# Weights of the four early modulation groups: loads without waits, into four separate buffers

## What was changed

The four early groups get a buffer each: group 0 keeps `ada`, groups 1 and 3 use the part of `z` that x does not fill (and `row` for the second half of group 3), group 2 uses `zpool`. Their loads have no waits, and each group has a semaphore of its own; TensorE waits once for both halves of a group. The first two loads of `win` come after the four groups instead of after the third. The counts of the late groups start from zero again. Since there are four more semaphores, GpSimd clears those of the projection phase at the start of the scan phase. The bytes moved and the arithmetic are the same.

```diff
+    HALF = HK * 512
+    spare = z[:].rearrange("p m c -> p (m c)")[:, NT * D:NZ * NTOK]
+
+    def half_of(flat):
+        return flat.rearrange("p (k c) -> p k c", k=HK)
+
+    zp = zpool[:].rearrange("p g c -> p (g c)")
+    early = ((ada[:, 0], ada[:, 1]),
+             (half_of(spare[:, 0:HALF]), half_of(spare[:, HALF:2 * HALF])),
+             (half_of(zp[:, 0:HALF]), half_of(zp[:, HALF:2 * HALF])),
+             (half_of(spare[:, 2 * HALF:3 * HALF]), half_of(row[:].rearrange("p b r c -> p (b r c)"))))
...
+    early_in = [sem(f"early_in{j}") for j in range(4)]
...
+    keep["spent"] = range(const_in.num, acc_zero.num + 1)
...
+        def load_early(j):
+            for h in range(2):
+                eng.dma_start(early[j][h], ada_v[h, :, :, j * 512:(j + 1) * 512]).then_inc(early_in[j], 16)
+
         def load_ada(j):
             for h in range(2):
-                if not isinstance(j, int) or j > 0:
-                    eng.wait_ge(ada_used, 2 * j - 1 + h)
-                if h == 0 and (not isinstance(j, int) or j >= NEARLY):
-
+                eng.wait_ge(ada_used, 2 * j - 1 + h)
+                if h == 0:
                     eng.dma_start(ada_b[0:1], io["ada_b"][ds(j * 512, 512)].unsqueeze(0)).then_inc(ada_in[0], 16)
                 eng.dma_start(ada[:, h], ada_v[h, :, :, ds(j * 512, 512)]).then_inc(ada_in[h], 16)
...
         eng.dma_start(cst[:], io["consts"]).then_inc(const_in, 16)
-        load_ada(0)
+        load_early(0)
         load_x(1)
         load_x(2)
         for j in range(1, NEARLY):
-            load_ada(j)
-            if j == 2:
-                for n in range(2):
-                    load_win(n)
+            load_early(j)
+        for n in range(2):
+            load_win(n)
...
             for h in range(2):
-                eng.wait_ge(ada_in[h], (i + NEARLY + 1) * 16 if h else i * 32 + (NEARLY + 2) * 16)
+                eng.wait_ge(ada_in[h], i * 16 + 16 if h else i * 32 + 32)
...
         def modulate(j):
 
+            eng.wait_ge(early_in[j], 32)
             for h in range(2):
-                eng.wait_ge(ada_in[h], 16 * (j + 1))
                 if h == 0 and j > 0:
                     eng.wait_ge(row_sb, j)
                 for k in range(HK):
-                    ins = eng.matmul(ps_row[k * CG:(k + 1) * CG], silu_c[:, h * HK + k], ada[:, h, k], start=h == 0, stop=h == 1,
+                    ins = eng.matmul(ps_row[k * CG:(k + 1) * CG], silu_c[:, h * HK + k], early[j][h][:, k], start=h == 0, stop=h == 1,
                                      skip_group_check=True)
                 ins.then_inc(ada_used, 1)
...
+        eng.sem_clear(keep["spent"])
         for c in range(3):
             kd(0, c)
```

More of the change, by code:

```diff
@@ L163, in project_phase @@
     ps_row, ps_mod = banks[6], banks[7]
+    cnt_in = sem("cnt_in")
     const_in = sem("const_in")
@@ L194, in project_phase @@
     pw_in = sem("pw_in")
-    cnt_in = sem("cnt_in")
     pool_chain = sem("pool_chain")
```

## The program it belongs to

```python
mod = jnp.einsum('bd,de->be', jax.nn.silu(cvec), ada_w) + ada_b      # ada_w: 1024 x 6144
sh1, sc1, gt1, sh2, sc2, gt2 = jnp.split(mod[:, None, :], N_MOD, axis=-1)
h = rms_norm(x, norm1) * (1.0 + sc1) + sh1
p = h @ w_in
...
m = jnp.concatenate([y_rwkv, y_pool.astype(y_rwkv.dtype)], axis=-1) @ w_out
x = x + gt1 * m
h = rms_norm(x, norm2) * (1.0 + sc2) + sh2
x = x + gt2 * expert_choice_ffn(h, w_router, w1, w3, w2)
```

## Where the time went without the edit

| | |
|---|---|
| median of 3 runs | 2974.24 us (2972.33 to 2977.69) |
| profiled execution, span | 2979.7 us |
| PE busy | 2687.4 us (90%) |
| DVE busy | 1165.6 us (39%) |
| ACT busy | 578.1 us (19%) |
| POOL busy | 567.3 us (19%) |
| PE busy from 0 to 64 us | 30.67 us |
| PE busy from 64 to 393 us (projections) | 314.28 us |

### Profiler output for the unedited kernel

How to read it: one execution, slowest core, us unless ns; L and a number is a source line. 1 busy time by engine, 2 the same in 40 slices (tenths; PEclk the granted TensorE clock), 3 DMA queues, 4 the chain that set the end, 5 groups by cost and what they waited for, 6 DMA issues and landing times. The chain is left out here.

```text
span 2979.7 us, 70758 instructions
## 1 busy us (share of the span) xinstructions
PE 2687.4 (90%) x30644; PEld 2394.4 (80%) x30644; DVE 1165.6 (39%) x3009; ACT 578.1 (19%) x1471; POOL 567.3 (19%) x569
## 2 busy tenths in 40 slices
PE   5998948787889988949999999999999999999991
PEld 3555528787778864429999999999999999999991
DVE  1498655555655452333222322133213321332125
ACT  4000144344443322310100010001000100010002
POOL 0693034444444330000000000000000000000003
PEclk7999969999999999969999999999999999999995
DMA  5522200000001004037768776877687777777753
GB/s 208 175 93 85 102 23 7 3 7 3 4 6 39 5 4 188 28 118 296 290 242 316 280 263 246 317 270 269 250 297 269 270 269 277 275 279 270 260 213 135
DMA packets 235232, 517.66 MB, mean 174 GB/s; under 512 B 9849, under 2 KB 42873, under 8 KB 234930
## 3 DMA queue, kind: packets, MB, share of 16 engines
q1 hardware_dynamic: 224402, 483.14, 43.9%
q0 software_dynamic: 8176, 21.83, 3.0%
q10 hardware_dynamic: 2480, 10.06, 0.8%
HBM read 488.68 MB, written 26.33 MB: 173 GB/s over the span
## 5 line engine op out<-in xcount | busy, mean ns | idle before, releaser
L2323 PE MATMUL ps_h<-xT,w1c 128*128 128x144 f32 x4096 | 547.1, 287 | 1.3 <-ACT xT L2129 1.3
L2323 PE MATMUL ps_h<-xT,w3c 128*128 128x144 f32 x4096 | 544.2, 286 | 0.0
L2323 PEld LDWEIGHTS ps_h<-xT,w1c 128*128 128x128 f32 x4096 | 520.4, 191 | 1.7 <-ACT xT L2129 1.7
L2323 PEld LDWEIGHTS ps_h<-xT,w3c 128*128 128x128 f32 x4096 | 519.8, 190 | 0.0
L2333 PE MATMUL ps_ye<-he,w2c 128*128 128x144 f32 x4096 | 512.3, 286 | 0.0
L2333 PEld LDWEIGHTS ps_ye<-he,w2c 128*128 128x128 f32 x4096 | 505.9, 190 | 0.0
L2278 DVE TENSOR_TENSOR u<-ps_h,sig 128x144 f32<-128x144 f32 x256 | 78.7, 307 | 888.7 <-ACT sig L2160 888.7
L572 PE MATMUL front_bank<-wide,win 128*128 128x384 f32 x912 | 299.6, 491 | 2.0 <-DVE wide L455 2.0
L2160 ACT ACTIVATE sig<-ps_h 128x144 f32<-128x144 f32 x256 | 74.5, 291 | 1065.6 <-PE ps_h L2323 1065.6
L572 PEld LDWEIGHTS front_bank<-wide,win 128*128 128x128 f32 x912 | 174.2, 192 | 129.4 <-issue 6.1
L2191 POOL DMA_INDIRECT acc<-ys,idx_s x16 | 25.8, 1616 | 1002.8 <-ACT ye_p L2149 871.9
(11 more groups left out here) (284 smaller groups left out, 3006.4 us busy)
## 6 DMA issues: line engine op xcount, KB each, us to landing
w1c<-in_w SPq DMA_DIRECT2D x64, 2048.0 KB, 8.1
w3c<-in_w SPq DMA_DIRECT2D x64, 2048.0 KB, 13.0
w2c<-in_w SPq DMA_DIRECT2D x64, 2048.0 KB, 13.2
ada<-in_ada_w SPq DMA_DIRECT2D x24, 1024.0 KB, 9.1
prow<-probsT ACTq DMA_DIRECT2D x17, 576.0 KB, 7.1
win<-in_w_in SPq DMA_DIRECT2D x19, 512.0 KB, 4.0
z<-in_x_all SPq DMA_DIRECT2D x3, 1536.0 KB, 17.0
acc<-zero SPq DMA_DIRECT2D x9, 512.0 KB, 6.5
```

The source lines that it names most:

```text
L2323: ins = eng.matmul(ps_h[g % 2][:, off:off + SLOTS], w[:, b, k, f * P:(f + 1) * P], xT[:, k], start=(k == 0), stop=(k == KT - 1))
```

## A guess before measuring

From about 40 us to the first projection, loads of groups 2 and 3 bound the kernel; 11.3 us from the groups and about 1 us from the clock made about 12 us less: 2962.5 us, range 2957 to 2969 us.

## Timing with the edit

Run time stayed within half a per cent, down by 0.34%.

The changed kernel took 2967.22 us (median of 5 runs, 2962.25 to 2968.87) against 2974.24 us; the ratio is 0.9966, 95% interval 0.9954 to 0.9978, which is 10.1 us less with an interval of 6.5 to 13.7 us. The span of the profiled execution is 2965.4 us. PE is busy for 2679.5 us (90%), DVE 1166.4 us, ACT 578.1 us, POOL 567.3 us.

What follows compares the result with a forecast made beforehand.

Steps and rivals of the forecast that it cites:

- The mechanism: Before the first projection, TensorE idles for loads of groups 2 and 3 issued only after buffer use; the change removes these waits.
- the step on the clock: In the first projection, a clock holding with fewer waits may give back about 1 us; otherwise total gain near 8.5 us.
- all that the front saves reaches the end: Behind the first projection TensorE runs almost without gaps, so time saved before it shortens the whole kernel equally.
- Group by group: Before the first projection, groups 2 and 3 take 3.75 us each, ending at 49.45 us, 11.3 us less.
- The loads are in time: Groups 2, 3 and two win tiles, 5.2 MB at 403 GB/s, start shortly after 28 us and land by about 42 us.
- hidden main cause: Rival in the front: the clock staying at 1.00 carries most of the 11.8 us gain, 8 or more; no chance given.
- The other side: Early weights delay x's last group by up to 13 us, ending near 2976 us; chance of slower by over 0.2%: 0.02.
- The clearing of the semaphores: At the start of the scan phase, it falls into a long idle time of GpSimd and costs nothing.

## Looking back

### Why the prediction was right, and what it had too high

The time moved the way that was forecast and lies in the range (2957 to 2969 us); the point, 2962.5 us, was 4.7 us too low. The mechanism held as forecast for the waits and for groups 2 and 3; the step on the clock missed, and so in part did the step that all that the front saves reaches the end.

**The main cause** is that the loads of groups 2 and 3 no longer wait for TensorE to free a buffer. In the kernel before each of these loads began only after a matmul had used the half before it, and took 5 to 8 us to land, so the groups ended 9 us apart (ScalarE copied their rows at 40.25, 49.25 and 58.20 us):

```profile
39.33 1.23 SPq L228 DMA_DIRECT2D ada<-in_ada_w  x2
...
45.59 3.96 SPq L228 DMA_DIRECT2D ada<-in_ada_w  x2
...
49.25 0.60 ACT L328 ACTIVATE mod_row<-front_bank 128x512 f32<-128x512 f32 x1 [8.40 <-PE front_bank L520]
...
56.14 1.93 PE L520 MATMUL front_bank<-ada,silu_c 128*32 128x512 f32 x8 [0.72 <-DMA ada<-in_ada_w]
...
58.20 0.60 ACT L328 ACTIVATE mod_row<-front_bank 128x512 f32<-128x512 f32 x1 [8.36 <-PE front_bank L520]
```

None of them could start before 39.33 us, although the DMA engines moved only 63 GB/s from 28 to 32 us and 4 GB/s from 36 to 40 us; from 42 to 54 us they were full (296 to 405 GB/s). In the changed kernel the same weights are moved in that empty time, at 381 to 388 GB/s from 28 to 40 us. Without the waits the groups follow each other after 3.69 us, the first projection starts 11.82 us earlier in the traces (50.91 against 62.73), and the kernel is 10.1 us faster (interval 6.5 to 13.7). With only these waits put back into the changed kernel the first projection started at 65.42 us and the ratio to the kernel before was 1.0009. That kernel loses more in the front than the kernel before, because it also waits for both halves of a group at once. With only the place of the win loads changed in the kernel before, the way from group 1 to the projection shrank by 1.57 us of 11.39 us. That leaves 9.82 us for the loads without waits, with what follows from them: about 1.7 us of it is the clock, which held at 1.00 once the waits were gone. From the start of the last weights' second half to the projection it took 6.59 us at 0.50 in the kernel before (56.14 to 62.73 us) and 4.89 us at 1.00 in the changed one (46.02 to 50.91 us).

**Group by group.** I had written 3.75 us for one group with its data at hand and an end of the last turned row at 49.45 us, 11.3 us less than before. The trace shows 3.69 us and 48.89 us, 11.83 us less, of which 0.43 us is an earlier start of group 1 (37.77 against 38.20 us), which no load explains: that part is luck. The term was right because it was taken from a row of group 1 in the kernel before, where the data was already there and the clock at full speed.

**The loads are in time.** Forecast: groups 2 and 3 and the two win tiles all in by about 42 us, at 403 GB/s. In the changed kernel no matmul of a group waited for a DMA. The last half of group 3 landed at 41.9 us (issued at 26.10 us, 15.8 us to landing), 3.2 us before TensorE turned to it at 45.14 us; the first win tile followed at 43.5 us, since the DMA moved only 299 GB/s from 40 to 42 us (151 from 42 to 44 us, 6 from 44 to 46 us). So the 403 GB/s were too much for win, which cost nothing, as the first projection began at 50.91 us. With win loaded ahead of group 3, without waits, the last half of group 3 landed 3.5 us later, TensorE waited 0.16 us for it, and the slack was gone.

**The clock.** I expected it to hold with fewer waits and to give back about 1 us in the first projection. It held in the groups (1.00 from 40 to 50 us, where it had been 0.50 from 46 us on), but it fell as the projection began (0.69 from 50 to 54 us, 0.50 from 52 to 54 us), after a stretch from 40 to 50 us in which TensorE was busy for 6.87 us of 10. The first projection took 17.51 us, as before (17.36). This step missed, by 1 us. With matmuls put into the idle times of the changed kernel the clock stayed at 1.00 and that projection took 16.28 us, 1.23 us less: the price was about right, but fewer waits were not enough to earn it. And the clock was no hidden main cause: with such matmuls in the kernel before, which held it at 1.00 through the waits, the last group's weights still came at 56.00 us. From there to the projection it took 1.68 us less, and from group 1 to the projection only 0.63 us less.

**"What the front saves reaches the end."** Nearly so. Of 11.82 us, 0.15 us went in the first projection and 0.65 us in the others, so the scan phase starts 11.02 us earlier (382.69 against 393.71 us). Most of the 0.65 us is one wait, at the only place in the projections where TensorE waits long for VectorE's modulation sums: 9.05 us in the changed kernel, 8.52 before. Of the kernel before:

```profile
231.30 1.87 PE L530 MATMUL front_bank<-mod_sum,front_ones 128*1 128x512 f32 x4 [8.52 <-DVE mod_sum L495]
```

and of the changed kernel:

```profile
220.15 1.87 PE L545 MATMUL front_bank<-mod_sum,front_ones 128*1 128x512 f32 x4 [9.05 <-DVE mod_sum L510]
```

In seven profiled executions this wait was 8.35 to 9.17 us, with 8.35 in a kernel with the change and 9.12 in one without it, so no run ties it to the change. Behind that, the scan phase takes 721.9 to 725.8 us in the seven, without order in it.

So 11.0 us is what the change saves up to the scan phase, against the 12 us of the forecast: 11.4 us from group 1 to the projection, where 11.3 us were forecast; 0.43 us by the earlier start of group 1, which is luck; nothing in place of the 1 us of the clock; and 0.80 us lost in the projections, where nothing was forecast to be lost. The measured ratio (10.1 us less, 6.5 to 13.7 us) contains the 11.0 us, and so does that of the changed kernel with only the order of the loads put back (0.9962, 11.3 us). Most of the 4.7 us between point and median is thus not explained by a step: 3.1 us of it lie between the 10.1 us of the ratio and the 7.0 us between the two medians. The kernel before itself had medians of 2974.24, 2977.45 and 2978.77 us in three sets of runs, and the forecast started from the lowest of them.

**The other side did not come.** I had priced that the early weights, queued at once, share the DMA engines with x's last group and delay it by up to 13 us. The load of that group landed at 24.1 us in the changed kernel (issued at 6.11 us, 18.0 us to landing) and at 24.3 us in the one before (issued at 6.51 us, 17.8 us), though up to 4 MB had been issued behind it by then. ScalarE began its squares of that group at 24.14 and 24.34 us. This agrees with what the Trainium skill says in DMA: Bandwidth & Descriptors, section Queues, rings and completion order: each DMA engine takes the descriptors of one ring in their order. Here the loads issued on the same queue behind x took nothing from it that could be measured.

**The clearing of the semaphores** costs nothing that can be seen: GpSimd's first work of the scan phase starts 12.95 us after the first load of that phase in both kernels (406.67 - 393.71 = 12.96 and 395.64 - 382.69 = 12.95).

### What to carry to other kernels

A load that waits for the use of the buffer before it cannot use the time in which the DMA engines are idle. Here they were nearly empty from 32 to 40 us, and the weights that could have come then were loaded from 39.33 us on, with TensorE waiting; each 1 MB took 5 to 8 us from issue to landing. Look for buffers that are empty in that phase: those borrowed here cost nothing that the traces show. Take the price of a round without waits from a round in the same trace that had its data (3.75 us read, 3.69 us measured), and look up what clock that round had. And read a saving of 10 us from the stage where it arises: one phase further on it was under a scatter of nearly 4 us.

### What the runs showed of the hardware that was not expected

Matmuls added to fill TensorE's idle times came with more time outside the profiled span. In the kernel before, the reported time was 1.8 to 2.2 us above its span in 20 runs; with 57 added matmuls in it, 5.0 to 5.6 us in 10 runs. That is why that kernel took 2979.87 us although its span was on average 1.2 us below that of the kernel before (2975.36 against 2976.59). With 18 added matmuls, in the changed kernel, it was 2.0 to 3.3 us in 4 runs, against 1.8 to 1.9 us in 5 runs without them. What this time is no run here shows.

Group 1 began at 36.67 to 38.20 us in seven executions, with the transposes ahead of it running at a mean clock of 0.74 (kernel before) to 0.89 (changed kernel with added matmuls) between 30 and 40 us, though the matmuls were added only behind that place. Such a start moves all that follows by up to 1.5 us, so the stages were compared from group 1 on.

The clock fell later than the idle time that came before it: in the changed kernel it was still at 1.00 from 48 to 50 us, where TensorE was busy for 0.90 of 2 us, and at 0.69 from 50 to 54 us, where it was busy for 3.09 of 4.
